# The epilogue of the last mLSTM head, two units later in the neighbourhood attention

**Profile.** One profiled execution on the slowest core, in us unless ns is written; L12 is line 12 of the kernel. 1 busy time (PEld: TensorE's weight loads), 2 busy tenths in 40 slices (PEclk: granted clock), 3 DMA queues, 4 the chain that ended last, 5 costly groups with the idle time before them and its releaser, 6 DMA issues.

```text
span 2721.7 us, 39351 instructions
## 1 busy us (share of the span) xinstructions
PE 2616.0 (96%) x15236; PEld 2175.7 (80%) x15236; DVE 1603.8 (59%) x1828; ACT 939.5 (35%) x1232; POOL 221.7 (8%) x256
## 2 busy tenths in 40 slices
PE   4999999999999998899999999999999999999997
PEld 3788888887544444688889999999999978787786
DVE  5544533573442267433878888888888853333335
ACT  3222111232233233322545555555555532222222
POOL 1000000000114244200000000000000010000000
PEclk8999999999999998999999999999999999999999
DMA  9855555785243252434223223233232352323223
GB/s 348 319 213 206 207 203 202 283 318 195 67 90 72 81 148 74 154 116 143 78 105 130 110 108 135 108 120 119 108 135 105 116 220 95 135 98 129 95 96 104
DMA packets 111208, 400.68 MB, mean 147 GB/s; under 512 B 23440, under 2 KB 40896, under 8 KB 80376
## 3 DMA queue, kind: packets, MB, share of 16 engines
q1 hardware_dynamic: 81456, 294.00, 30.9%
q0 software_dynamic: 15680, 88.28, 8.7%
q10 hardware_dynamic: 14000, 17.44, 1.8%
HBM read 362.21 MB, written 37.47 MB: 147 GB/s over the span
## 4 chain that ended last, share of the span: by engine, by line
PE 55%; DVE 2%; DMA 1%; issue 0%; ACT 0%; POOL 0%; DVEq 0%; SPq 0%; ACTq 0%
PE f_ps L2554 25%; PE f_late_ps L2611 12%; PE f_ps L2611 10%; PE f_first_ps L2611 6%; PE f_late_ps L2578 0%; DVE h L2520 0%; DMA f_raw<-in_w_up 0%; DMA f_u_raw<-u_spill 0%; PE f_ps L2565 0%; DVE x_lo L2374 0%; DVE h L2368 0%; PE f_first_ps L2630 0%; DVE f_lo L2199 0%; DVE f_c L2323 0%; PE f_ps L2578 0%
## 5 line engine op out<-in xcount | busy, mean ns | idle before, releaser
L2554 PE MATMUL f_ps<-f_u_hi,f_hi 128*128 128x512 f32 x671 | 263.9, 393 | 5.9 <-DVE f_u_lo L2237 5.1
L2554 PE MATMUL f_ps<-f_u_hi,f_lo 128*128 128x512 f32 x671 | 263.4, 393 | 0.0
L2554 PE MATMUL f_ps<-f_u_lo,f_hi 128*128 128x512 f32 x671 | 263.2, 392 | 0.0
L2301 DVE SCALAR_TENSOR_TENSOR h<-f_ps,mod,h 128x512 f32<-128x512 f32 (+1 forms) x76 | 57.1, 751 | 326.6 <-PE f_ps L2554 326.6
L607 PE MATMUL i_ps<-hn_hi,i_hi 128*128 128x512 f32 x608 | 240.5, 395 | 0.0
L607 PE MATMUL i_ps<-hn_hi,i_lo 128*128 128x512 f32 x608 | 239.7, 394 | 0.0
L607 PE MATMUL i_ps<-hn_lo,i_hi 128*128 128x512 f32 x608 | 238.5, 392 | 0.0
L1953 ACT ACTIVATE f_hi<-f_raw 128x1408 fp32r<-128x1408 f32 (+1 forms) x82 | 123.0, 1500 | 301.4 <-PE f_ps L2554 293.6
L2278 DVE TENSOR_TENSOR f_lo<-f_s,f_hi 128x1024 fp32r<-128x1024 f32 x160 | 195.5, 1222 | 42.3 <-ACT f_hi L1983 42.3
L481 DVE TENSOR_TENSOR i_lo<-i_raw,i_hi 128x2048 fp32r<-128x2048 f32 x38 | 87.0, 2291 | 218.3 <-ACT i_hi L349 218.3
L1983 ACT ACTIVATE f_hi<-f_s 128x1024 fp32r<-128x1024 f32 x160 | 168.6, 1054 | 77.4 <-PE f_late_ps L2611 34.6
(11 more groups left out here) (403 smaller groups left out, 6788.1 us busy)
## 6 DMA issues: line engine op xcount, KB each, us to landing
f_raw<-in_w_up SPq DMA_DIRECT2D x88, 1024.0 KB, 5.0
i_ring<-in_ada_rest POOLq DMA_DIRECT2D x64, 1024.0 KB, 5.3
f_raw<-in_w_down SPq DMA_DIRECT2D x64, 704.0 KB, 4.0
i_raw<-in_w_in SPq DMA_DIRECT2D x38, 1024.0 KB, 4.8
i_ring<-in_ada_first SPq DMA_DIRECT2D x32, 1024.0 KB, 7.4
f_raw<-in_w_out SPq DMA_DIRECT2D x16, 1024.0 KB, 4.8
u_spill<-f_u SPq DMA_DIRECT2D x44, 256.0 KB, 2.0
f_u_raw<-u_spill POOLq DMA_DIRECT2D x44, 256.0 KB, 7.2
```

The costliest lines, as they stand in the source:

```text
L2301: nc.vector.scalar_tensor_tensor(ht, pt[s][:, :], mod[:, bass.ds(group * KT + m, 1), 0:1].rearrange("p a b -> p (a b)"), ht, ALU.mult, ALU ...
L2554: mm = nc.tensor.matmul(pt[s][:, :], m[:, k, :], v(k, slice(0, SEQ)), start=(k == 0 and n == 0), stop=(k == len(ks) - 1 and n == 2))
```

**Timings so far.**

- median of 3 runs: 2719.05 us (2715.95 to 2723.74)
- profiled execution, its time / its span: 2723.41 us / 2721.7 us
- TensorE matmul busy: 2616.0 us (96% of the span)
- VectorE / ScalarE / GpSimd busy: 1603.8 / 939.5 / 221.7 us
- mean granted TensorE clock: 0.986
- chain that ended last: PE 55%, DVE 2%, DMA 1%, the rest 0%

**Reference program.**

```python
def step(carry, inp):                              # mLSTM, one chunk, one direction
    ...
    num = w_st[..., None] * jnp.einsum('bhvd,bhtd->bhtv', C, qc) + jnp.einsum('bhts,bhsv->bhtv', a, vc)
    den = w_st * jnp.einsum('bhd,bhtd->bht', n, qc) + a.sum(axis=-1)
    h = num / jnp.maximum(jnp.abs(den), jnp.exp(-m_t))[..., None]
...
h_lat = h_lat + flip(hl)                           # sum of the two directions
...
return (h.transpose(0, 2, 1, 3).reshape(o.shape) * o).astype(o.dtype)   # output gate

# neighbourhood attention, one row of queries
s_loc = jnp.einsum('bqhd,brqchd->bhqrc', qr, kn).astype(jnp.float32) * scale + bias
s_ctx = jnp.einsum('bqhd,bkhd->bhqk', qr, k_ctx).astype(jnp.float32) * scale
p = jax.nn.softmax(jnp.concatenate([s_loc.reshape(B, H, GRID_W, n_loc), s_ctx], axis=-1), axis=-1).astype(v.dtype)
...
out_lat = jnp.concatenate([mla_lat, ml_lat, na_lat], axis=-1) @ w_out
```

**Change tried.** In the neighbourhood attention, VectorE's part of the last mLSTM head's epilogue (floors, two reciprocals, two scalings) is issued at units 2 to 6 where it was at units 0 to 4; TensorE's two spreads at units 5 and 6 where they were at 3 and 4; GpSimd's sum and gate behind unit 7 where they were behind unit 5. No operation is added or left out.

```diff
@@ stage_heads, block.tensor
                 def after(u):
-                    if u in (3, 4):
-                        two.spread(pe, ML_H - 1, u - 3)
+                    if u in (5, 6):
+                        two.spread(pe, ML_H - 1, u - 5)
@@ block.vector
                 def after(u):
-                    two.finish(dve, u)
+                    if u >= 2:
+                        two.finish(dve, u - 2)
                     if u == 11:
@@ block.gpsimd
                 def after(u):
-                    if u == 5:
+                    if u == 7:
                         two.added(pool, ML_H - 1)
                         two.gated(pool, ML_H - 1)
```

**Predicted.** VectorE was taken to bound the first units, TensorE everything from the output projection. About 7 us of stall gave about 2726 us, a clock fall (about half) near 2732 us; predicted 2729 us, between 2723 and 2735.

**Effect.** The edit hardly moved the run time (+0.22%).

| | before | changed |
|---|---|---|
| median | 2718.96 us (8 runs, 2715.95 to 2727.27) | 2726.65 us (8 runs, 2725.01 to 2733.37) |
| ratio to before, 95% interval | | 1.0022, [1.0013, 1.0032] |
| profiled execution, time / span | 2723.41 / 2721.7 us | 2726.58 / 2724.9 us |
| TensorE matmul busy, granted clock | 2616.0 us, 0.986 | 2608.0 us, 0.988 |

What follows compares the result with a forecast made beforehand.

Steps and rivals of the forecast that it cites:

- VectorE sets the pace in the first units: First attention units: VectorE busy 5.73 of 6 us; moving its epilogue work two units on returns only about 0.5 us.
- Normalization, sum and gate stand in a row behind unit 7's reciprocal: GpSimd behind unit 7: 1076.7 + 2.2 (normalization) + 2.5 (sum) + 2.5 (gate) = 1083.9 us; ScalarE's read of head 0 waits.
- Unit 9 and all behind it come some 7 us later: ScalarE's read of head 0 goes from 1076.30 to about 1084.0 us, delaying unit 9 and later ones some 7 us.
- The loads queued behind the gate stay about hidden: Loads behind GpSimd's gate come later by as much as the gate and should stay about hidden.
- The delay reaches the end: Output projection starts only after the attention, with TensorE the bound from there, so 7 us reach the end: about 2726 us.
- After the stall the clock falls at a chance of about half: After TensorE idles some 7 us, a low clock makes the second values product up to 5.3 us longer: near 2732 us.
- The way to the other side: First units run ahead of the epilogue, clock stays up, shorter stall, about 3 us in sum: 2722 us; within 0.3% 0.36.

**Why the prediction was right, and where its size was off.**

The main cause of the measured loss: GpSimd's gate of the last mLSTM head, behind unit 7, starts only after VectorE's reciprocal of unit 7, which stands behind unit 8's maximum, and unit 8's scores come behind a TensorE product of 5.3 us; ScalarE's read of the first attention head waits for the gate, 8.16 us in the trace, and holds VectorE (7.58 us) and TensorE (8.51 us) with it. With the gate alone put back behind unit 5, and the rest of the change kept, the kernel took 2717.04 us against 2718.67 us before, ratio 1.000 [0.999, 1.001]; with the gate alone moved in the kernel before, it took 2730.84 us, ratio 1.0047 [1.0033, 1.0061]. That the read stands ahead of unit 8's exponential in ScalarE's queue is read from the traces; no run put the read elsewhere.

Point by point:

- *VectorE sets the pace in the first units, and moving its work two units on gives back about 0.5 us by unit 7.* Right: unit 8's start came 35.57 us after unit 0's, where it had been 36.26. VectorE is as full in these units as it was (busy for 5.83 of 6 us from 1050 to 1056 us, before 5.73).
- *Normalization, sum and gate stand in a row behind unit 7's reciprocal, and the gate ends at 1083.9 us.* Right in mechanism and size. As unit 0 began at 1038.90 us in the profile before, the forecast puts the gate's end 45.0 us and ScalarE's read 45.1 us after unit 0's start; in the changed kernel the read came at 44.98 us (1079.29 - 1034.31). The order in the queue holds the rest up: unit 8's exponential had its maximum by 1072 us and ran at 1079.79, behind the read. The Trainium skill says the same, in "PSUM — Partial Sum Buffer", section "Engine vs sequencer instructions": the queues of ScalarE, VectorE and GpSimd are strictly first in, first out. The trace agrees, with 8.16 us of ScalarE's idle time ahead of one read.
- *Unit 9 and all behind it come some 7 us later.* Right: 46.22 us after unit 0's start in place of 39.24, so 6.98 us.
- *The loads queued behind the gate stay about hidden.* Right: the one idle time that ends with such a load is 0.65 us on ScalarE, and from unit 12 to the output projection it takes 29.35 us, before 29.34.
- *The delay reaches the end, since the projection starts only after the attention.* Right for the stage: 9.39 us at the projection's first matmul. The medians differ by 7.7 us, with an interval of 3.5 to 8.7 us, so some 1 to 2 us of the stretch don't show in the whole time. That remainder stays open; what follows the stage differs by up to 3 us from one profile to another (1599.1 to 1602.1 us).
- *After the stall the clock falls at a chance of about half, and then the second values product takes up to 5.3 us longer.* The clock did fall, to 0.50 from 1080 to 1086 us. The term of the sum that was mis-sized is its price: 2.4 us, not 5.3. The clock was back before the product was well under way (5.63 us instead of 5.32); what ran slowly were two groups of transposes (1.51 and 1.49 us in place of 0.84 and 0.85) and one unit's scores (2.77 in place of 1.46). With eight extra products put into TensorE's wait the clock stayed at 1.00 there, and units 9 to 12 took 12.31 us, as before, in place of 14.71.
- *The chances.* The forecast of 2729 us leaned on that price; with 7.0 us of stall and 2.4 us of clock it would have been about 2728 us. The measured 2726.65 us lies close to 2726 us, the prediction's sum without any clock term, though the clock did fall; that closeness is luck, made by the 1 to 2 us that are missing from the whole time. Slower by over 0.3% was held the likelier case, at 0.60, and the measured 0.22% lies within 0.3%, which had 0.36. The way to the other side, a shorter stall with about 3 us in sum and a clock that stays up in the first units, did not come: ScalarE stood for 8.16 us, and the clock fell to 0.60 from 1050 to 1056 us.

**What to carry to other kernels.**

Work that is put behind unit n of another pipeline starts when unit n's own inputs come, not when the engine is free: look up what the instruction ahead of it waits for. Here, with GpSimd's sum and gate (5 us) one unit further back, behind unit 6, the gate ended 3.1 us behind TensorE's product of 5.3 us, but the read that needs it waited only 0.62 us, and the kernel took 2716.91 us, ratio 0.9998 [0.9987, 1.0009]. The second unit further back put both behind a reciprocal that itself came only behind that product, and cost 7 us in the stage. In this kernel everything queued behind the consumer on ScalarE waited with it, so the place of such filler work must be chosen by the consumer's time and not by the producer's free time.

**What the runs showed of the hardware.**

The stall here cost more than its length: 8.51 us without a matmul were followed by a granted clock of 0.50 (the level of 1.2 GHz), and units 9 to 12 took 2.4 us longer. The Trainium skill describes this in "TensorE: Matmul & The Clock Gate", section "What's actually happening": throttled is the default state and activity releases it. The trace agrees, with 0.50 after the wait and 1.00 in the same place where TensorE had extra products.

Not expected: the clock also falls in a place that a change doesn't touch. Around units 14 and 15 the granted clock was 1.00 before and in the changed kernel. With the gate behind unit 6 it fell to 0.54, with the extra products to 0.55, with the gate put back behind unit 5 to 0.72; in the first two the third values product took 6.90 and 6.93 us instead of 5.32. The work there is the same in all these kernels. TensorE was busy for 2.94 of the 6 us ahead of the fall to 0.54; in the profile before the change it was busy for 2.50 of 6 us in the same place, and the clock stayed at 1.00. So one profile differs from another by up to 2.2 us in that stretch (31.55 and 31.57 against 29.34 us). With one profile of each kernel it isn't shown whether the edits or chance decide it, and the pieces of a stage are to be compared one by one.
